# Copies of the next group's Q out of PSUM, one step earlier in attention

### Which function is being tuned?

```python
q = jnp.transpose(q, (0, 2, 3, 1, 4)) * (HEAD_DIM ** -0.5)       # 16 heads = 4 KV groups x 4 heads
...
sc = jnp.einsum("bhgqd,bhnd->bhgqn", qb, kc)                     # compressed branch
pc = masked_softmax(sc, cmp_end[None, :] <= t[:, None], -1)
o_c = jnp.einsum("bhgqn,bhnd->bhgqd", pc, vc)
ssel = jnp.einsum("bhgqd,bhqnkd->bhgqnk", qb, kg)                # selected blocks
...
sw = jnp.einsum("bhgqd,bhkd->bhgqk", qb, kwb)                    # sliding window
...
o = gb[..., 0:1] * o_c + gb[..., 1:2] * o_s + gb[..., 2:3] * o_w
return o @ w_o
```

### What does the change do?

The copies of both chunks move one step ahead in the instruction streams of ScalarE and VectorE: from the steps 4 and 9 of a group to the steps 3 and 8. The instructions, the matmuls and the waits between them stay as they are; `j // 5` gives the same chunk for the old steps and for the new.

```diff
@@ attention_act
                 for n, h in mod_half_at(s):
                     mod_half_act(act, n, h)
-                if g + 1 < NKV and j in (4, 9):
+                if g + 1 < NKV and j in (3, 8):
                     q_heads_act(act, g + 1, j // 5)
```

### What did one profiled run look like?

How to read it: one execution, slowest core, us unless ns; L and a number is a source line. 1 busy time by engine, 2 the same in 40 slices (tenths; PEclk the granted TensorE clock), 3 DMA queues, 4 the chain that set the end, 5 groups by cost and what they waited for, 6 DMA issues and landing times.

```text
span 1601.2 us, 17947 instructions
## 1 busy us (share of the span) xinstructions
PE 1253.5 (78%) x6409; PEld 973.3 (61%) x6409; DVE 1101.4 (69%) x1201; ACT 770.8 (48%) x964; POOL 267.0 (17%) x330
## 2 busy tenths in 40 slices
PE   0499969249999999519966899999914999999950
PEld 0377748127777777317964676776812777777730
DVE  5558674738888898583645676654473888888837
ACT  0223322217777777432422455566221777777732
POOL 2011110300000000130000454544030000000012
PEclk8599989569999999759957799999956999999975
DMA  8567853309999999832311232322430999999942
GB/s 299 201 220 235 276 189 145 117 29 344 377 389 393 384 389 397 298 130 77 116 49 38 83 105 94 105 106 80 145 118 29 351 391 382 393 389 388 393 166 84
DMA packets 107406, 355.99 MB, mean 222 GB/s; under 512 B 7746, under 2 KB 16062, under 8 KB 107342
## 3 DMA queue, kind: packets, MB, share of 16 engines
q1 hardware_dynamic: 82920, 268.47, 44.7%
q0 software_dynamic: 19568, 69.78, 12.6%
q10 hardware_dynamic: 4854, 16.88, 2.6%
HBM read 329.89 MB, written 25.21 MB: 222 GB/s over the span
## 4 chain that ended last, share of the span: by engine, by line
PE 43%; issue 21%; DVE 18%; DMA 7%; ACT 7%; POOL 3%; ACTq 1%; DVEq 0%; POOLq 0%; SPq 0%
PE bank L203 11%; PE bank L205 10%; PE bank L204 10%; DVE acc L318 3%; PE bank L1713 2%; ACT w_hi L939 2%; PE bank L1731 2%; DMA xg<-scratch_u,tok 2%; DVE xt L432 1%; DMA raw<-in_w_down_dram 1%; DVE ln_stat L404 1%; PE bank L1701 1%; DMA ada<-in_ada_w_dram 1%; DVE us L386 1%; POOL prob L1945 1%
## 5 line engine op out<-in xcount | busy, mean ns | idle before, releaser
L945 DVE TENSOR_TENSOR w_lo<-raw,w_hi 128x2048 fp32r<-128x2048 f32 x189 | 433.5, 2298 | 83.6 <-ACT w_hi L939 83.6
L939 ACT ACTIVATE w_hi<-raw 128x2048 fp32r<-128x2048 f32 x189 | 362.3, 1918 | 86.8 <-PE bank L205 76.5
L203 PE MATMUL bank<-w_lo,xe_hi 128*128 128x512 f32 x512 | 212.0, 414 | 5.8 <-DVE xe_lo L902 5.3
L205 PE MATMUL bank<-w_hi,xe_hi 128*128 128x512 f32 x512 | 203.9, 398 | 0.0
L204 PE MATMUL bank<-w_hi,xe_lo 128*128 128x512 f32 x512 | 203.7, 398 | 0.0
L198 DVE TENSOR_TENSOR w_lo<-raw,w_hi 128x2048 fp32r<-128x2048 f32 x37 | 85.3, 2310 | 153.4 <-ACT w_hi L193 153.0
L193 ACT ACTIVATE w_hi<-raw 128x2048 fp32r<-128x2048 f32 x37 | 70.4, 1909 | 160.6 <-PE bank L205 158.9
L203 PE MATMUL bank<-u_lo,w_hi 128*128 128x512 f32 x320 | 133.4, 417 | 12.7 <-DVE q L1615 9.3
L875 POOL DMA_INDIRECT xg<-scratch_u,tok x32 | 33.9, 1058 | 602.5 <-DVE tok L869 601.9
L205 PE MATMUL bank<-u_hi,w_hi 128*128 128x512 f32 x320 | 129.8, 406 | 0.0
L204 PE MATMUL bank<-u_hi,w_lo 128*128 128x512 f32 x320 | 129.8, 406 | 0.0
(11 more groups left out here) (255 smaller groups left out, 2345.0 us busy)
## 6 DMA issues: line engine op xcount, KB each, us to landing
raw<-in_w_gu_dram SPq DMA_DIRECT2D x128, 1024.0 KB, 8.1
raw<-in_w_down_dram SPq DMA_DIRECT2D x64, 1024.0 KB, 8.4
ada<-in_ada_w_dram POOLq DMA_DIRECT2D x64, 512.0 KB, 5.7
scratch_y<-ye ACTq DMA_DIRECT2D x32, 512.0 KB, 7.6
ada<-in_ada_w_dram SPq DMA_DIRECT2D x32, 512.0 KB, 3.8
raw<-in_conv_w_in_dram SPq DMA_DIRECT2D x12, 1024.0 KB, 10.2
rows<-scratch_mods POOLq DMA_DIRECT2D x12, 512.0 KB, 4.6
raw<-in_w_kv_dram SPq DMA_DIRECT2D x6, 1024.0 KB, 8.6
```

The source lines that it names most:

```text
L203: nc.tensor.matmul(o, lh, rl, start=start, stop=False)
L205: return nc.tensor.matmul(o, lh, rh, start=False, stop=stop)
L939: nc.scalar.activation(w_hi[:, hslot, :], raw[:, slot, :], ACT.Copy).then_inc(hi_done, 1)
L945: nc.vector.tensor_tensor(w_lo[:, slot, :], raw[:, slot, :], w_hi[:, hslot, :].bitcast(F32), ALU.subtract).then_inc(lo_done, 1)
```

### How fast was the old version?

| what | value |
|---|---|
| median of 3 runs | 1605.09 us (1601.73 to 1605.34) |
| profiled execution | 1602.93 us, its span 1601.2 us |
| busy, share of the span | TensorE (PE) 78%, VectorE (DVE) 69%, ScalarE (ACT) 48%, GpSimd (POOL) 17% |
| chain that ended last | PE 43%, issue 21%, DVE 18%, DMA 7%, ACT 7%, POOL 3% |
| attention steps | about 880 to 1115 us of the span |

### What did the forecast say?

It took TensorE, nearly always busy in attention, to set the pace. Gains of 5.7 (wait) and 2.4 (clock) less a 1.5 loss gave 6.6 us, so 1598.5 us, range 1593.5 to 1603.0.

### What happened to the run time?

Change in run time: +0.86%.

The changed kernel takes 1618.63 us (median, 1614.54 to 1619.86), the kernel before 1603.23 us beside it (1601.73 to 1605.34). The ratio is 1.0086, 95% interval 1.0071 to 1.0101: slower, by about 14 us (15.4 between the medians).

The account below looks back on a forecast made before the run.

Parts of the forecast that it names:

- The wait of the second chunk's first matmul goes: Attention, step 5: TensorE's wait for VectorE's copy out of the shared bank, three times, 9.3 us in all, disappears.
- A new wait of about 1.2 us at step 5: Step 5's transposes wait for delayed maxima; 3.1 less 1.2 leaves 1.9 us gained per group, 5.7 in three.
- the clock term: In the 10 us behind the old wait, half the clock loss regained: some 0.8 us per group, 2.4 in three.
- A loss of about 1.5 us over three groups at step 9: Second chunk's copy moved to step 8: step 9's delayed maxima meet TensorE's shorter steps, costing about 1.5 us.
- The forecast's own other side: Six moved copies each hold TensorE 3.1 us: 18.6 against 9.3 saved, about 1614.4 us; slower by over 0.3%: chance 0.05.
- This copy had a step of slack before: The second chunk's copy, moved to step 8, was said to have had a step of slack at its old place.

### Why was the prediction wrong?

1598.5 us was forecast, 6.6 us faster; the kernel became about 14 us slower.

**The main cause.** Moving the second Q chunk's copies from step 9 to step 8 puts the VectorE copy, and the accumulation behind it, ahead of step 9's row maxima. In the first group they start 4.1 us after their first scores are complete, in the two others 3.1, and the exponentials and GpSimd's scaling start late with them. TensorE has no Q matmuls in steps 9 and 10 to fill the time, and waits at step 10 for a free score bank and for the scaled probabilities: 4.3 us in the first group, 3.2 in each of the two others, 10.7 in all. With this half of the change alone the kernel took 1624.28 us against 1604.94, a ratio of 1.0127 or 20.4 us more. With VectorE's copy behind step 9's maxima and the rest as changed, it took 1606.07.

**"The wait of the second chunk's first matmul goes": right.** The three waits of 3.10 us are gone from the trace. With the first chunk's copies alone moved the kernel took 1598.71 us, a ratio of 0.9969 or about 5.0 us less than before. That TensorE stops in this one place was too strong: it waited 17.1 us in attention, 9.3 of them there.

**"A new wait of about 1.2 us at step 5": right in kind, too small.** It measured 0.49 + 1.41 = 1.9 us a group, 2.1 us more in three groups than was put down. With the clock term of 2.4, the forecast for this half was 5.7 + 2.4 = 8.1; it brought 5.0. The clock term itself was not measured alone: the trace with this half moved has 27.3 us of attention at 1.2 GHz where the kernel before has 34.1.

**"A loss of about 1.5 us over three groups at step 9": the step that failed.** The sentence named the right place, the delayed maxima that meet TensorE's shorter steps, and then gave it 0.5 us a group with no row behind the size. By the same sum as for step 5, a delay of 3 us with no Q matmuls to cover it is a wait of about 3 us: 3.2 to 4.3 were measured, 10.7 in three groups where 1.5 was put down. The time rose by 20.4 with these copies alone moved, more than the waits; in the trace of that kernel TensorE is also busy 4.1 us longer with the same instructions, with 40.9 us at 1.2 GHz against 34.1, and the rest stands in no trace. The forecast's own other side, in which each of the six copies holds TensorE for the whole 3.1 us by the delayed maxima, was the truth for this chunk and not for the first.

**"This copy had a step of slack before": right, and misread.** Slack in when a result is needed says that moving it earlier brings nothing. It does not say that the earlier place is free. At its old place, the end of step 9, the copy delayed the maxima of step 10, whose transposes stand behind six Q matmuls and the compressed scores of the next group: in the first group TensorE reached them at 945.90, 2.6 us after GpSimd had begun to scale, and did not wait. In the third group, behind which no Q matmuls stand, they waited 0.7 us. The old place was the covered one.

That cover decides was tried directly. In the kernel with only the first chunk's copies moved, taking the Q matmuls out of step 5 and into steps 6 to 8 raised the time from 0.9969 to 1.0019 of the kernel before, and the wait of the scores for the exponentials appeared at step 5, 1.3 us a group. What of the second half's 20 us beyond its waits is clock stays open.

### What carries over to other kernels?

An instruction moved earlier on an engine that runs in order delays whatever it now stands in front of: price it by the chain that it pushes back, at the place where it lands, and not by its own length or by the wait that it removes. The price is the delay less the work that the bounding engine has to do before it needs the result, so look for the step that has such work and put the copy there. A change that makes the same move in two places is two changes; here one brought 5 us and the other cost 20.

### What did the runs show of the hardware?

TensorE's granted clock did not fall only behind waits. In the kernel before, from 946 to 948 us, it is at 0.50 (1.2 GHz) while TensorE is busy all of those 2 us and waited for nothing; it had waited last at 935.48, for 0.53 us, and what ran just before the fall were the compressed scores, 32 columns each. The Trainium skill ("TensorE: Matmul & The Clock Gate", What's actually happening) gives two states, 1.2 GHz when idle and 2.4 GHz when busy. The two levels agree with the rows; that the lower one follows idleness does not hold for this stretch, if busy is what the profile counts.

Nor does the time at the low clock follow the waits from kernel to kernel. With VectorE's second copy behind the maxima, 17.1 us of attention ran at 1.2 GHz beside 19.3 us of waits; with the first chunk alone moved it was 27.3 beside 14.5. These are single executions, so the clock's share of the differences between kernels stays open.
